# Two shapes of packed matmul regrouped by eight k, transposes made whole, and an attention order with the value slabs apart

**Trace summary.** The page is one execution under the profiler, slowest core; times in us unless marked ns, Lnnn a source line. Parts: engine busy times, 40 slices in busy tenths (PEclk is TensorE's granted clock), DMA queues, the critical chain, the costliest instruction groups (busy, mean ns, idle before and its releaser), DMA issues.

```text
span 502.3 us, 10800 instructions; the slowest of 8 cores (498.6 to 502.3 us)
## 1 busy us (share of the span) xinstructions
PE 454.1 (90%) x4392; PEld 348.0 (69%) x4392; DVE 322.6 (64%) x692; ACT 226.6 (45%) x463; POOL 10.0 (2%) x13
## 2 busy tenths in 40 slices
PE   0718989999996999999999999999699999999995
PEld 0518879889996999999999999956554332233431
DVE  6879999788876999999998676621730103333311
ACT  1692211477564876767766565611341212221220
POOL 2000111000000000000000000000000000000000
PEclk9959999999998999999999999999869899999999
DMA  8900653659961698798987987692996499881000
GB/s 212 334 5 10 110 110 64 106 132 320 297 214 52 189 293 270 233 276 267 241 253 205 300 242 200 244 325 98 322 323 240 164 291 312 297 284 52 1 1 21
DMA packets 30685, 99.34 MB, mean 198 GB/s; under 512 B 3563, under 2 KB 13101, under 8 KB 25261
## 3 DMA queue, kind: packets, MB, share of 16 engines
q1 hardware_dynamic: 29117, 96.07, 63.5%
q10 hardware_dynamic: 1520, 2.58, 1.6%
HBM read 97.40 MB, written 1.25 MB: 196 GB/s over the span
## 4 chain that ended last, share of the span: by engine, by line
PE 82%; DVE 9%; ACT 4%; DMA 2%; issue 2%; SPq 0%; DVEq 0%; ACTq 0%
PE ps L958 20%; PE ps L1026 13%; PE ps L959 9%; PE ps L1030 7%; PE ps L962 4%; PE ps L960 4%; PE ps L961 4%; PE ps L1217 4%; PE ps L858 3%; DMA u<-uraw 2%; PE ps L1107 2%; PE ps L1043 2%; PE ps L914 1%; DVE cpow L1351 1%; PE ps L1039 1%
## 5 line engine op out<-in xcount | busy, mean ns | idle before, releaser
L1416 DVE TENSOR_TENSOR w_lo<-raw,w_hi 128x1024 fp32r<-128x1024 f32 (+1 forms) x88 | 104.7, 1195 | 20.4 <-ACT w_hi L647 20.4
L647 ACT ACTIVATE w_hi<-raw 128x1024 fp32r<-128x1024 f32 (+1 forms) x88 | 91.2, 1040 | 55.3 <-PE ps L959 30.2
L958 PE MATMUL ps<-xu,w_hi 128*128 128x424 f32 x176 | 55.9, 373 | 0.0
L958 PE MATMUL ps<-act,w_hi 128*128 128x420 f32 x176 | 53.2, 368 | 0.0
L960 PE MATMUL ps<-xu,w_hi 128*128 128x212 f32 x176 | 48.7, 277 | 3.4 <-DVE xu L1465 3.4
L962 PE MATMUL ps<-xu,w_lo 128*128 128x212 f32 x176 | 49.1, 279 | 0.0
L961 PE MATMUL ps<-xu,w_hi 128*128 128x212 f32 x176 | 48.7, 277 | 0.0
L858 PE MATMUL ps<-cst,win_t 128*128 128x128 f32 x256 | 32.6, 289 | 15.5 <-DVE win_t L1343 14.3
L959 PE MATMUL ps<-xu,w_lo 128*128 128x212 f32 x176 | 46.0, 261 | 0.0
L959 PE MATMUL ps<-act,w_lo 128*128 128x210 f32 x176 | 45.5, 259 | 0.0
L858 PEld LDWEIGHTS ps<-cst,win_t 128*128 128x128 f32 x256 | 31.1, 202 | 16.7 <-DVE win_t L1343 15.0
(11 more groups left out here) (313 smaller groups left out, 783.4 us busy)
## 6 DMA issues: line engine op xcount, KB each, us to landing
raw<-w_up SPq DMA_DIRECT2D x44, 512.0 KB, 5.5
raw<-w_glu SPq DMA_DIRECT2D x16, 512.0 KB, 10.6
raw<-w_dn SPq DMA_DIRECT2D x16, 448.0 KB, 5.6
big_act<-w_up SPq DMA_DIRECT2D x7, 1024.0 KB, 8.1
big<-w_up SPq DMA_DIRECT2D x6, 1024.0 KB, 18.2
big_raw<-w_up SPq DMA_DIRECT2D x5, 1024.0 KB, 5.0
big<-w_dn SPq DMA_DIRECT2D x5, 1024.0 KB, 6.9
toep<-kern_scratch SPq DMA_DIRECT2D x64, 64.0 KB, 3.1
```

Source lines behind the costliest of these rows:

```text
L647: run(w_hi[:, s % NSPL, 0:n], raw_of(s), ACT.Copy).then_inc(hi_done, 1)
L958: mm(acc_of(a, 2 * n), hi, x[:, k, :, :].rearrange("p e n -> p (e n)"), start=start, stop=False)
L1416: tt(w_lo[:, s % NSPL, n], raw_of(s)[:, n], f32(w_hi[:, s % NSPL, n]), ALU.subtract).then_inc(lo_done, 1)
```

**Timings so far.**

| what | before |
|---|---|
| time, median of 3 executions | 503.72 us (503.4 to 508.52) |
| profiled execution, its own time | 504.11 us |
| its span on the slowest core (core 1) | 502.3 us |
| spans of the 8 cores | 498.6 to 502.3 us |
| PE busy | 454.1 us, 90% of the span |
| VectorE (DVE) busy | 322.6 us, 64% |
| ScalarE (ACT) busy | 226.6 us, 45% |
| DMA moved | 99.34 MB, mean 198 GB/s |
| query projection | from 331.5 us to 344.1 us |
| first scores (L1098) start | 354.21 us |
| h1 is read from PSUM (ACT L795) | 390.82 us |
| last piece of the up projection ends | 475.46 us |
| mean granted TensorE clock, core 1 | 0.961 |

**Reference program.**

```python
def conv_ffn(h, w_up, conv_w, w_down):          # 1024 -> 2 x 2816 -> 1024
    up = h @ w_up
    up = causal depthwise convolution of width 3 over tokens (up, conv_w)
    gate, val = jnp.split(up, 2, axis=-1)
    return (jax.nn.silu(gate) * val) @ w_down

def sink_attend(q, k, v, bias, sink):           # 16 heads of 64, 4 key-value heads
    s = jnp.einsum('bnqkgd,bnskd->bnkgqs', q, k) * (HEAD_DIM ** -0.5) + bias[None]
    sk = sink[None, None, :, :, None, None]
    m = jnp.maximum(jnp.max(s, axis=-1, keepdims=True), sk)
    p = jnp.exp(s - m)
    p = p / (jnp.sum(p, axis=-1, keepdims=True) + jnp.exp(sk - m))
    return jnp.einsum('bnkgqs,bnskd->bnqkgd', p, v)

# layer 2 on the residual h
h = h + window_sink_attention(rms_norm(h, attn_norm), k_sh, v_sh, w_q, sinks, w_o)
h = h + conv_ffn(rms_norm(h, ffn_norm[1]), ffn_w_up[1], ffn_conv[1], ffn_w_down[1])
out = rms_norm(h, final_norm)[:, N_META:]
```

**Change tried.**

- `packed` becomes `packed_own` and `packed_past`. In the query projection and in every piece the own-token matmuls of all eight k come first and then the past-token matmuls of all eight k; in the output projection they are grouped by the two k of a quad. Weight buffers are given back by the past-token matmuls.
- `unpacked` becomes `turned`: whole 128x128 transposes, four for own tokens and two for past ones, each into a bank of its own. Own and past columns are then gathered by ScalarE and VectorE, for the pieces into a new SBUF tile `u66`, which the convolution reads instead of PSUM.
- The value projection writes both key parts to one bank, its second slab comes after the first scores, and VectorE scales the values after the first quad's softmax start.
- `shares` is gone: VectorE multiplies the probabilities (66x840) by the reciprocals in place, and TensorE transposes them with a plain identity.
- The folds of the identity that the norm uses are made later.

```diff
@@ -281,7 +281,7 @@
     ot = z.put("ot", KD * NQ)[:].rearrange("p (k n) -> p k n", k=KD)
-    shares = z.put("shares", 2 * 4 * NQ)[:].rearrange("p (b s n) -> p b s n", b=2, s=4)
+    u66 = z.put("u66", 8 * NQ)[:].rearrange("p (q m n) -> p q m n", q=2, m=4)
     z = Zone(Z_PROB, HEADS * KEYS)
@@ -385,17 +386,27 @@
         o1, o1_past = ps[:, 6, :], ps[:, 7, 0:256]
-        x1_ps = lambda q: ps[:, 2 + q, 0:4 * NQ]
         up_ps = lambda j: ps[:, 6 * (j % 2), :]
         up_past = lambda j: ps[:, 6 * (j % 2) + 1, 0:256]
-        ut_ps = lambda q: ps[:, 4 + q, 0:4 * NQ]
+        turned_own = lambda bank, q, tiles: ps[:, bank, 0:tiles * P].rearrange("p (m q n) -> p q m n", m=tiles, q=2)[:, q]
+        def turned_past(bank, q, tiles):
+            per = tiles // 2
+            return ps[:, bank, 0:per * P].rearrange("p (i g n) -> p g i n", i=per, g=4)[:, 2 * q:2 * q + 2, :, 0:PAST]
+        def past_cols(o, q, tiles):
+            per = tiles // 2
+            return o[:, q, 0:tiles, 0:PAST].rearrange("p (g i) n -> p g i n", i=per)
+        by_half = lambda o: o.rearrange("p (q m) n -> p q m n", q=2)
         y1 = ps[:, 3, :]
         pt_ps = lambda n, at, slots: ps[0:VP[n][1] - VP[n][0], 2 + n, at * NQ:(at + slots) * NQ]
-        qt_ps = lambda half: ps[:, 4 + half, 0:4 * NQ]
         ot_ps = lambda quad: ps[:, 4 + quad % 2, 0:2 * NQ]
@@ -782,6 +793,10 @@
             run(qtok[:, :], ps[:, 6, :], ACT.Copy, scale=rq[0]).then_inc(q_copied, 1)
+            eng.wait_ge(qt_full, 1)
+            for q in range(2):
+                ins = run(by_half(qt)[:, q, :, PAST:NQ], turned_own(4, q, 4), ACT.Copy)
+            ins.then_inc(qt_copied, 1)
             exponentials(0)
@@ -809,12 +824,18 @@
                 eng.wait_ge(ut_full, j + 1)
+                n = FW[j] // P
+                if j >= 1:
+                    eng.wait_ge(conv1_done, 2 * j)
+                run(u66[:, :, 0:n, PAST:NQ], ps[:, 4, 0:FW[j]].rearrange("p (m q n) -> p q m n", m=n, q=2), ACT.Copy
+                    ).then_inc(own_back, 1)
+                eng.wait_ge(own_back, j + 1)
                 if j >= 1:
                         m = q * KF + 4 * j + n
-                        ins = run(cv[q][:, n * CHUNK:(n + 1) * CHUNK], ut_ps(q)[:, n * NQ + PAST:(n + 1) * NQ], ACT.Copy,
+                        ins = run(cv[q][:, n * CHUNK:(n + 1) * CHUNK], u66[:, q, n, PAST:NQ], ACT.Copy,
                                   scale=cw[:, 1, PAST, m:m + 1])
@@ -1020,37 +1041,42 @@
-            def packed(own, past, x, k, weights, width, start, stop):
+            def packed_own(own, x, k, weights, width, start, stop):
                 for q in range(2):
-                    mm(own[q * CHUNK:(q + 1) * CHUNK, 0:width], x[:, k, PAST:NQ], weights[:, q * width:(q + 1) * width],
-                       start=start, stop=stop)
+                    ins = mm(own[q * CHUNK:(q + 1) * CHUNK, 0:width], x[:, k, PAST:NQ],
+                             weights[:, q * width:(q + 1) * width], start=start, stop=stop)
+                return ins
+            def packed_past(past, x, k, weights, width, start, stop):
                 for g in range(4):
-            def unpacked(o, q, own, past, width):
-                per = width // 2 // P
-                rows = slice(q * CHUNK, (q + 1) * CHUNK)
-                for n in range(width // P):
-                    tr(o[:, n * NQ + PAST:(n + 1) * NQ], own[rows, n * P:(n + 1) * P], ident[rows, rows])
-                firsts = ident.rearrange("p (g c) -> p g c", g=4)[:, 2 * q:2 * q + 2, 0:PAST]
-                tiles_of = o[:, 0:2 * per * NQ].rearrange("p (g i n) -> p g i n", g=2, i=per)
-                for i in range(per):
-                    ins = mm(tiles_of[:, :, i, 0:PAST], past[:, i * P:(i + 1) * P], firsts, start=True, stop=True)
+            def turned(bank, own, past_bank, past, tiles):
+                for n in range(tiles):
+                    tr(ps[:, bank, n * P:(n + 1) * P], own[:, n * P:(n + 1) * P], ident)
+                for i in range(tiles // 2):
+                    ins = tr(ps[:, past_bank, i * P:(i + 1) * P], past[:, i * P:(i + 1) * P], ident)
                 return ins
             pe.wait_ge(xq_done, KD)
-            for n in range(B_Q, B_O):
-                big_wait(n)
-                for i in range(2):
-                    k = 2 * (n - B_Q) + i
-                    ins = packed(o1, o1_past, xq, k, big[n % len(big)][:, i * D:(i + 1) * D], 512, k == 0, k == KD - 1)
-                ins.then_inc(big_used, 1)
+            two_k = lambda n, k: big[n % len(big)][:, k % 2 * D:(k % 2 + 1) * D]
+            for k in range(KD):
+                n = B_Q + k // 2
+                if k % 2 == 0:
+                    big_wait(n)
+                packed_own(o1, xq, k, two_k(n, k), 512, k == 0, k == KD - 1)
+            for k in range(KD):
+                n = B_Q + k // 2
+                ins = packed_past(o1_past, xq, k, two_k(n, k), 512, k == 0, k == KD - 1)
+                if k % 2 == 1:
+                    ins.then_inc(big_used, 1)
@@ -1064,34 +1090,31 @@
-            for half in range(2):
+            def values(half):
                 s = S_KV + 2 + half
-                pe.wait_ge(dn_added, KD)
                 pe.wait_ge(hi_done, s + 1)
                     k = half * (KD // 2) + i
-                    for n, (a, b) in enumerate(VP):
-                        o = ps[0:b - a, n, 0:KVH * HD]
+                    for n in (0, 1) if k < KD - 1 else (1, 0):
+                        a, b = VP[n]
+                        o = ps[0:b - a, 2, n * KVH * HD:(n + 1) * KVH * HD]
                         hi, lo = (w[:, s % NSPL, i * KVH * HD:(i + 1) * KVH * HD] for w in (w_hi, w_lo))
-                        mm(o, xkv[:, k, 0, a:b], hi, start=k == 0, stop=False)
+                        mm(o, xkv[:, k, 0, a:b], hi, start=k == 0 and n == 0, stop=False)
                         mm(o, xkv[:, k, 1, a:b], hi, start=False, stop=False)
-                        ins = mm(o, xkv[:, k, 0, a:b], lo, start=False, stop=k == KD - 1)
+                        ins = mm(o, xkv[:, k, 0, a:b], lo, start=False, stop=k == KD - 1 and n == 0)
                 ins.then_inc(slab_used, 1)
-            def query_transposes(half):
-                if half == 0:
-                    pe.wait_ge(q_copied, 1)
-                    pe.wait_ge(past_scaled, 1)
-                    pe.wait_ge(kt_done, 2)
-                unpacked(qt_ps(half), half, qtok, qpast, 512).then_inc(qt_full, 1)
+            def query_transposes():
+                pe.wait_ge(q_copied, 1)
+                pe.wait_ge(past_scaled, 1)
+                pe.wait_ge(kt_done, 2)
+                turned(4, qtok, 5, qpast, 4).then_inc(qt_full, 1)
             def scores(quad):
-                pe.wait_ge(qt_copied, quad // 2 + 1)
+                pe.wait_ge(qt_copied, 2)
                 if quad >= 1:
                     pe.wait_ge(score_done, quad)
-                else:
-                    pe.wait_ge(v_done, 2)
                 for s in range(4 * quad, 4 * quad + 4):
@@ -1102,10 +1125,11 @@
                     pe.wait_ge(pt_copied, quad)
+                else:
+                    pe.wait_ge(v_done, 2)
                 for n, (a, b) in enumerate(VP):
                     for at in range(4):
-                        ins = mm(pt_ps(n, at, 1), prob[0:NQ, 4 * quad + at, a:b], shares[0:NQ, quad % 2, at, :],
-                                 start=True, stop=True)
+                        ins = tr(pt_ps(n, at, 1), prob[0:NQ, 4 * quad + at, a:b], ident[0:NQ, 0:NQ])
                 ins.then_inc(pt_full, 1)
@@ -1137,14 +1161,16 @@
                 for k in range(2 * quad, 2 * quad + 2):
-                    ins = packed(o1, o1_past, ot, k, big[n % len(big)][:, k % 2 * D:(k % 2 + 1) * D], 512, False,
-                                 k == KD - 1)
+                    packed_own(o1, ot, k, two_k(n, k), 512, False, k == KD - 1)
+                for k in range(2 * quad, 2 * quad + 2):
+                    ins = packed_past(o1_past, ot, k, two_k(n, k), 512, False, k == KD - 1)
                 ins.then_inc(big_used, 1)
-            for half in range(2):
-                query_transposes(half)
+            values(0)
+            query_transposes()
             residual_rows()
             scores(0)
+            values(1)
             scores(1)
@@ -1162,8 +1188,7 @@
             pe.wait_ge(h1_past_copied, 1)
-            for half in range(2):
-                unpacked(x1_ps(half), half, h1, h1_past, 512).then_inc(x1_full, 1)
+            turned(2, h1, 3, h1_past, 4).then_inc(x1_full, 1)
@@ -1171,18 +1196,20 @@
                 per = BIG // (2 * w)
+                at = lambda k: piece_end(j) - KD // per + k // per
+                weights = lambda k: big[at(k) % len(big)][:, k % per * 2 * w:(k % per + 1) * 2 * w]
                 for k in range(KD):
                         pe.wait_ge(x1_done, k // 4 + 1)
-                    n = piece_end(j) - KD // per + k // per
                     if k % per == 0:
```

(78 more changed lines are left out.)

**After the run.** Run time went down by 5.9%.

The changed kernel takes 475.94 us (median), against 504.2 us for the kernel before, which is 28 us less. The ratio of the means is 0.9413, 95% interval 0.9343 to 0.9483. The profiled execution took 476.07 us; its slowest core (core 6) has a span of 474.3 us, the others 469.0 to 472.5 us.

A forecast was written before the change was run, and what follows sets the result against it. From 331 us to the end TensorE was taken to set the time, apart from the attention's start. The sum was 503.7 - 14 - 1 - 8 - 3 = 477.7; the forecast was 477.5 us, range 471 to 485.

The forecast's parts named there:

- Grouping in the pieces and the query projection: Up-projection pieces and query projection: grouping eight k saves 14 of 16 surcharges of 0.144 us, 2.0 us per piece, 14 us.
- Output projection: Output projection: grouping halves its switches between the two matmul shapes, saving 1 us.
- Whole transposes: Transposes at query, x1 and six pieces: 1.86 us becomes an estimated 0.75 at eight such places, saving 8 us.
- the forecast of 1.1 us: Transposes at x1, one of the eight places: 1.86 us now, six whole ones at an estimated 0.12 take 0.75.
- Attention: Attention: value slab moved into idle time and cheaper softmax transposes, against more VectorE scaling and remaining half clock; net 3 us saved.
- the second value slab: Attention start: first scores no longer wait for this slab, whose 3 us fill TensorE's idle stretch.
- the softmax transposes: Attention: half the instructions save 1.5 us per quad at half clock, 0.8 at full clock.
- VectorE's scaling of the probabilities: Attention: VectorE scales 66x840 elements instead of 66x264, an estimated 0.6 us more per quad.
- half clock that would stay: Attention: some half-clock time will stay, counted within the net 3 us without a size of its own.
- Extra copies and later release of the buffers: Pieces: copies of about 0.8 us lie in over 5 us of slack; buffers freed later set no limit yet.
- The forecast's way to a slower kernel: Small tiles pay their surcharge at each k whatever the order, copies and scaling join the path: 511 us; slower 0.02.

**Why the prediction was right, and where a term was not.**

The forecast was 477.5 us in a range of 471 to 485; the kernel takes 475.9 us instead of 504.2. The main cause of the difference is shown: TensorE loses 0.144 us each time that it goes from matmuls in two 64-column halves of the array to matmuls in four 32-column groups or back, and the change takes most of these changes of shape away. With only this grouping put into the kernel before, the ratio was 0.9743 (interval 0.9713 to 0.9773), 13 us less; with only this grouping taken out of the changed kernel it took 489.9 us, 14 us more. That is half of the 28 us from either side. The other half is mainly the attention (8 us come back when its two changes are undone) and the whole transposes (7.6 us by the trace; 1.05 of it per piece stays when the grouping alone is undone).

- **Grouping in the pieces and the query projection, forecast 14 us.** Measured 13.2 us: 2.0 in the query projection (12.6 to 10.6 us) and 1.87 in each of six pieces. The reading that carried it was right. Four own-token instructions took 1.01 us where they alternated with the other shape, and 0.867 us in the down projection, which has the same shape without alternation. When changes were made after every 1, 2, 4 and 8 k, a piece took 13.43, 12.28, 11.85 and 11.57 us, 0.143 to 0.144 us for each change. Letting the destination bank alternate instead cost nothing (24 instructions took 5.30 us either way). The width of the moved columns does not matter either: the last piece, with half the columns, also saves 1.87 us. What TensorE does in the 0.144 us is not shown by any run. The Trainium skill states in "TensorEngine Tiling (Array Packing)", Key Properties, that changing the tiling mode, not just the tile, drains the engine. The runs agree in so far as a change of shape has a price, 0.144 us. The forecast counted seven places at 2.0 us, 14 of 16 prices saved in each; a piece saves 13, since its transposes still interrupt the own-token run and 3 blocks are left.
- **Output projection, forecast 1 us.** Measured 1.2 us at full clock: own and past blocks of two k take 1.87 + 1.00 us where they took 2 x (1.01 + 0.57).
- **Whole transposes, forecast 8 us.** Measured 7.6 us: 1.05 between pieces (five times, 1.86 to 0.81 us), 1.2 behind the query projection (1.86 to 0.66), 0.5 at x1, 0.7 at the last piece. At x1 (the turned h1) the forecast of 1.1 us was too high: the transposes became 1.0 us shorter, but TensorE then waits 0.6 us for VectorE's scaling of the first half, which before ran behind the transposes of the second half.
- **Attention, forecast 3 us net: the mis-sized term.** Measured 7.6 us by the trace (10.0 us less from the query projection's end to the reading of h1, without 1.2 each for output projection and query transposes). With both attention changes undone the kernel took 483.4 us, 8 us more than with them. The forecast had 3 us for the second value slab, 1.5 + 1.5 + 0.8 + 0.8 = 4.6 for the softmax transposes, and 4 x 0.6 = 2.4 against them for VectorE's scaling of the probabilities, which leaves some 2 us more against them for half clock that would stay. The transposes gave 6.3 us in the two profiles (9.36 to 3.03), not 4.6: at full clock a quad takes 0.62 us, not 0.8, and the first one, 3.10 us at half clock before, takes 0.71. The scaling was paid once, not four times: only ahead of the first quad does TensorE wait for it (one wait of 1.8 us in the waits view), 1.04 us after and 0.44 us before; the later ones run while TensorE is at other work of the attention. Also on the path, and not in the forecast, is VectorE's 0.87 us of value scaling between the first and the second quad's softmax. And the half-clock stretch went from 13.6 to 6.9 us. With the second value slab put back in front, the way to h1 was 2.4 and 3.1 us longer on two cores, so that term was right.
- **Clock in piece 0, not in the forecast.** On two of eight cores before, the slowest one among them, TensorE fell to half clock for two k of piece 0, which cost about 1.6 us there. It did not on any core after. With the grouping alone put into the kernel before it fell there on five cores, and on none in three kernels of the experiments that keep the whole transposes; why is not shown.
- **Extra copies and later release of the buffers, forecast to cost nothing.** Right. ScalarE's and VectorE's busy time rose by 5.9 and 3.5 us, yet ScalarE still waits for TensorE at each piece. This is a row of the waits view after (engine, line, waited for: us in total, times, longest):

```profile
ACT utok L823 <- PE ps L1055: 28.6, 6, 8.7
```

  The DMA share was 0.96 to 1.04 in every 5 us from 390 to 440 us, and TensorE shows no wait for a transfer there.
- **The sum.** 13.2 + 1.2 + 7.6 + 7.6 + 1.6 = 31.2 us in the second layer. The slowest core after began it 3.2 us later than the slowest before, with the code ahead of it unchanged, so the spans differ by 28.0 us. The forecast was near partly by luck: 4.6 us too little for the attention and 1.6 us for the clock in piece 0 stood against 3.2 us of difference between cores and 1.0 us too much for the grouping, the output projection and the transposes together. It was not right in every term.

The forecast's way to a slower kernel, 511 us, was that small tiles pay at every k whatever the order, and that the copies and the scaling come onto the path. The 64 past-token instructions in a run took 3.59 us, 0.449 per eight, where they took 0.57 alternating: they pay once.

**What to carry to other kernels.**

Where TensorE uses the array in more than one tile shape, look in the chain for a block of one shape that stands alone and compare it with a long run of the same shape: the difference is the price of a change (0.144 us here). Reordering independent accumulations into long runs takes it away, and cost nothing here, where 18 buffers could be held longer. When pricing an operation on another engine per repetition, ask at each repetition whether TensorE waits for it; here one of four did. What lies in a stretch at half clock is about twice as dear (a quad's transposes 3.10 us against 1.62), so instructions removed there are worth more than their full-clock time. Work moved into a wait gave here about its own length: 2.4 and 3.1 us for a value slab of some 3 us.

**What the runs showed of the hardware.**

- A change between two tile shapes costs TensorE 0.143 to 0.144 us at full clock, per change and for both shapes (own-token blocks of 4, 8 and 16 instructions take 1.01, 1.87 and 3.58 us, past-token blocks of 8, 16 and 64 take 0.57, 1.00 and 3.59). Alternating the PSUM bank within one shape costs nothing that can be seen (5.30 us for 24 instructions either way), nor does the change of weight buffer after every two k (the step from 8 to 16 instructions, across a buffer, is 0.86 us per four as within one).
- The half-clock stretch lasts 13.6 us on most cores with the attention of before and 6.9 us on all cores with the new one, though on the slowest cores TensorE's busy time in the 5 us ahead of it was almost the same (1.83 and 2.11 us). With the attention's two changes undone in the changed kernel it is back at 13.6 or 13.7 us on six cores and 17.1 on two, and with only the matmul grouping undone it is 6.8 to 10.3 us, so most of it comes from the attention. With either change alone undone it was 13.7 us instead of 6.9 on one core, and 13.7 and 10.3 instead of 10.2 on the next, so neither is singled out, and why the stretch is shorter is open.
